# A recurrent mixer with its vector work reordered, and both output projections split into three products

### What is the reference?

```
for l in range(2):
    m = even_mixer(h) if l == 0 else odd_mixer(h)
    x = x + gate1 * m
    x = x + gate2 * ffn(modulate(x))       # l = 0: dense SwiGLU; l = 1: top-2 of 8 experts

def even_mixer(h):                         # Fourier mixer and neighbourhood attention
    return concat([fourier(h), attention(h)]) @ na_w_out      # (384 x 1024) @ (1024 x 1024)

def odd_mixer(h):                          # pooling mixer and bidirectional RWKV-7, 12 heads of 64
    proj = h @ rw_w_in
    c = pool_mix(proj[:, :256])
    d = rwkv7_bidir(centred_shift(proj[:, 256:]))
    return concat([c, d]) @ rw_w_out                          # (384 x 1024) @ (1024 x 1024)

# rwkv7_bidir, for each head and in both directions, one step of the scan:
sa = s @ kk_t
s  = s * w_t - outer(sa, kk_t * a_t) + outer(v_t, k_t)
o_t = s @ r_t
# then per head: (o - mean) * rsqrt(var + eps) * gn_w + gn_b, plus a bonus, times a gate
```

### Which lines change?

The output projection of each layer no longer multiplies f32 by f32. Weight and input are each split into a high part in fp32r (a copy by ScalarE) and a low part in fp32r (a subtraction by VectorE), and three products are summed: high by high, high by low, low by high. The loop over the eight weight row blocks becomes the outer one, so that all six result tiles finish in the last block. In layer 1 the first three row blocks of the weight are loaded during the recurrent mixer, into the buffer of its normalized input, once the last projection that reads it is done; the other five are loaded as before. The gated tiles get two buffers in place of six.

In the recurrent mixer VectorE's work for the next pair is cut into smaller parts and put between the two halves of the levels and between the steps of the chain; the previous pair's norm moves from levels 2 and 4 to the place behind the chain, and `os` moves ahead of the first mask of the next pair. The scan's output gets two buffers. The diff, cut to its core (the names that number the semaphores' steps are moved to match):

```diff
 def mixed_buffers(R, sb, l):
-    R.w_out, R.w_out_in = sb(f"w_out{l}", [P, KT, D]), [R.sem(f"w_out{l}_{q}") for q in range(4)]
-
-
-def mixed_loads(R, sp, w_out):
-    for q in range(4):
-        sp.dma_start(R.w_out[:, 2 * q:2 * q + 2, :], w_out[2 * q * P:(2 * q + 2) * P, :].rearrange("(k p) n -> p k n", p=P))\
-            .then_inc(R.w_out_in[q], 16)
+
+    R.w_out = sb(f"w_out{l}", [P, KT, D]) if l == 0 else sb(f"w_out{l}", [P, KT - 3, D])
+
+
+def w_out_rows(R, l, a, b):
+
+    if l == 0:
+        return R.w_out[:, a:b, :]
+    early = R.HT[:, :, :].rearrange("p k n -> p (k n)").rearrange("p (k n) -> p k n", n=D)
+    return early[:, a:b, :] if b <= 3 else R.w_out[:, a - 3:b - 3, :]
+
+
+def mixed_loads(R, q, l, which):
+    w_out = R.I[("na_w_out", "rw_w_out")[l]][0]
+    for n in which:
+        a, b = OUT_PIECES[l][n]
+        q.dma_start(w_out_rows(R, l, a, b), w_out[a * P:b * P, :].rearrange("(k p) n -> p k n", p=P)).then_inc(R.w_out_in[l][n], 16)
...
-        W, loaded = R.w_out, R.w_out_in
-        Y = sb(f"gated{l}", [P, 6, BANK])
-        done, gated = R.sem(f"mixed_done{l}"), R.sem(f"mixed_gated{l}")
+        row = lambda k: w_out_rows(R, l, k, k + 1).rearrange("p k n -> p (k n)")
+        landed = [R.w_out_in[l][next(i for i, (a, b) in enumerate(OUT_PIECES[l]) if a <= k < b)] for k in range(KT)]
...
-                for t in range(TT):
-                    for h in range(2):
-                        for k in range(KT):
-                            if t == 0 and h == 0 and k % 2 == 0:
-                                pe.wait_ge(loaded[k // 2], 16)
-                            mm = nc.tensor.matmul(R.B[2 * t + h][:, :], R.MT[:, k, t * P:(t + 1) * P], W[:, k, h * BANK:(h + 1) * BANK],
-                                                  start=(k == 0), stop=(k == KT - 1))
-                        mm.then_inc(done, 1)
+                for k in range(KT):
+                    s = k % OUT_SPLIT
+                    pe.wait_ge(w_low, k + 1)
+                    pe.wait_ge(m_low, k + 1)
+                    for u, (t, h) in enumerate(units):
+                        tok, cols = slice(t * P, (t + 1) * P), slice(h * BANK, (h + 1) * BANK)
+                        nc.tensor.matmul(R.B[u][:, :], MH[:, s, tok], WH[:, s, cols], start=(k == 0), stop=False)
+                        nc.tensor.matmul(R.B[u][:, :], MH[:, s, tok], WL[:, s, cols], start=False, stop=False)
+                        mm = nc.tensor.matmul(R.B[u][:, :], ML[:, s, tok], WH[:, s, cols], start=False, stop=(k == KT - 1))
+                        if k == KT - 1:
+                            mm.then_inc(done, 1)
+                        elif u == 5:
+                            mm.then_inc(w_used, 1)

             @block.scalar
             def _(act):
+                for k in range(KT):
+                    act.wait_ge(landed[k], 16)
+                    if k >= OUT_SPLIT:
+                        act.wait_ge(w_used, k - OUT_SPLIT + 1)
+                    nc.scalar.activation(WH[:, k % OUT_SPLIT, :], row(k), ACT.Copy).then_inc(w_high, 1)
+                    nc.scalar.activation(MH[:, k % OUT_SPLIT, :], R.MT[:, k, :], ACT.Copy).then_inc(m_high, 1)
                 tables_for(R, ACT.Sqrt, 1)

             @block.vector
             def _(dve):
-                for u in range(6):
-                    t, h = divmod(u, 2)
+                for k in range(KT):
+                    dve.wait_ge(w_high, k + 1)
+                    nc.vector.tensor_tensor(WL[:, k % OUT_SPLIT, :], row(k), WH[:, k % OUT_SPLIT, :], ALU.subtract).then_inc(w_low, 1)
+                    dve.wait_ge(m_high, k + 1)
+                    nc.vector.tensor_tensor(ML[:, k % OUT_SPLIT, :], R.MT[:, k, :], MH[:, k % OUT_SPLIT, :], ALU.subtract).then_inc(m_low, 1)
+                for u, (t, h) in enumerate(units):
                     dve.wait_ge(done, u + 1)
-                    nc.vector.tensor_tensor(Y[:, u, :], R.B[u][:, :], R.mix_gate[:, min(t, 1), h * BANK:(h + 1) * BANK], ALU.mult)\
+                    if u >= 2:
+                        dve.wait_ge(added, u - 1)
+                    nc.vector.tensor_tensor(Y[:, u % 2, :], R.B[u][:, :], R.mix_gate[:, min(t, 1), h * BANK:(h + 1) * BANK], ALU.mult)\
                         .then_inc(gated, 1)

             @block.gpsimd
             def _(pool):
-                for u in range(6):
-                    t, h = divmod(u, 2)
+                for u, (t, h) in enumerate(units):
                     x = R.X[:, t, h * BANK:(h + 1) * BANK]
                     pool.wait_ge(gated, u + 1)
-                    nc.gpsimd.tensor_tensor(x, x, Y[:, u, :], ALU.add)
+                    nc.gpsimd.tensor_tensor(x, x, Y[:, u % 2, :], ALU.add).then_inc(added, 1)
...
+                sp.wait_ge(projected, proj_at("v", LAST))
+                mixed_loads(R, sp, 1, (0,))
...
-                    if j:
-                        act.wait_ge(dve_done, dve_at(f"yn.{j - 1}"))
+                    if j >= 2:
+                        act.wait_ge(dve_done, dve_at(f"yn.{j - 2}"))
...
+                def in_level(l, x, j):
+
+                    if (l, x) == (0, "up"):
+                        log_sum(j, 0)
+                    elif (l, x) == (1, "xm"):
+                        log_sum(j, 1)
+                    elif (l, x) == (1, "up"):
+                        before_own(j)
+                    elif (l, x) == (2, "xm"):
+                        after_own(j)
+                    elif (l, x) == (2, "up"):
+                        backward(j)
+                    elif l == 3:
+                        key_norm(j, 0 if x == "xm" else 1)
+                    elif (l, x) == (4, "up"):
+                        keys(j)
...
+                        if j < LAST:
+                            between(2 * s, j + 1)
...
+                        if j < LAST:
+                            between(2 * s + 1, j + 1)
+                def between(gap, j):
+
+                    if gap == 1:
+                        operand(j, 0)
+                        operand(j, 1)
+                    elif gap in (2, 3):
+                        operand(j, gap)
+                    elif 4 <= gap < 7:
+                        shifted_values(j, gap - 4)
...
                             v.tensor_tensor(dst[:, t, :, :], dst[:, t, :, :], four(B[3 + t][:, 0:256]), ALU.add).then_inc(dve_done, dve_inc(f"up{l}_{t}.{j}"))
-                        if more and l == 0:
-                            log_sums(j + 1)
-                        if more and l == 1:
-                            before_and_after(j + 1)
-                        if l == 2 and j:
-                            out_norm(j - 1)
-                        if more and l == 2:
-                            backward(j + 1)
-                            key_norm(j + 1)
-                        if more and l == 3:
-                            keys(j + 1)
-                        if more and l == 4:
-                            operands(j + 1)
-                        if l == 4 and j:
-                            finished(j - 1)
+                        if more:
+                            in_level(l, "up", j + 1)
                     chains(j)
-                    if more:
-                        shifted_values(j + 1)
-                        first_inverse(0, j + 1)
+                    if j:
+                        out_norm(j - 1)
+                        finished(j - 1)
                     dve.wait_ge(pe_done, pe_at(f"out.{j}"))
                     dve.wait_ge(act_done, act_at(f"vu.{j}"))
-                    v.tensor_tensor(OS[:, :], OS[:, :], B[6][:, 0:TOK], ALU.add).then_inc(dve_done, dve_inc(f"os.{j}"))
+                    v.tensor_tensor(OSs[:, j % 2, :], OSs[:, j % 2, :], B[6][:, 0:TOK], ALU.add).then_inc(dve_done, dve_inc(f"os.{j}"))
+                    if more:
+                        first_inverse(0, j + 1)
...
```

More of the change, by code:

```diff
@@ L48 @@
 DENSE_RAW, DENSE_SPLIT, DENSE_DOWN = 4, 3, 3
+OUT_SPLIT = 2
 FFE = 1408
@@ L132, in build @@
         R.rows_cleared = R.sem("rows_cleared")
+        R.w_out_in = [[R.sem(f"w_out{l}_in{n}") for n in range(len(OUT_PIECES[l]))] for l in range(2)]
         R.x_loaded, R.mod_small = R.early_sem("x_loaded"), R.early_sem("mod_small_loaded")
@@ L413, in layer0 @@
                     fourier(R, ahead=first_pair)
-                    attention(R, ahead=lambda sp: mixed_loads(R, sp, R.I["na_w_out"][0]))
+                    attention(R, ahead=lambda sp: mixed_loads(R, sp, 0, range(4)))
                     def first_tiles(sp):
@@ L876, in mixed @@
     with stack:
-        W, loaded = R.w_out, R.w_out_in
-        Y = sb(f"gated{l}", [P, 6, BANK])
-        done, gated = R.sem(f"mixed_done{l}"), R.sem(f"mixed_gated{l}")
+        row = lambda k: w_out_rows(R, l, k, k + 1).rearrange("p k n -> p (k n)")
+        landed = [R.w_out_in[l][next(i for i, (a, b) in enumerate(OUT_PIECES[l]) if a <= k < b)] for k in range(KT)]
+        MH, ML = sb(f"mixed_high{l}", [P, OUT_SPLIT, TOK], F32R), sb(f"mixed_low{l}", [P, OUT_SPLIT, TOK], F32R)
```

(93 more changed lines are left out.)

17 lines of the change are left out of this document (10 added, 7 removed).

### Where does the old version spend its time?

How to read it: one execution, slowest core, us unless ns; L and a number is a source line. 1 busy time by engine, 2 the same in 40 slices (tenths; PEclk the granted TensorE clock), 3 DMA queues, 4 the chain that set the end, 5 groups by cost and what they waited for, 6 DMA issues and landing times. The chain is left out here.

```text
span 1815.1 us, 33539 instructions
## 1 busy us (share of the span) xinstructions
PE 1563.8 (86%) x13261; PEld 1229.5 (68%) x13261; DVE 1128.4 (62%) x1495; ACT 723.6 (40%) x1101; POOL 265.4 (15%) x276
## 2 busy tenths in 40 slices
PE   4779989799999987789898888868589999999982
PEld 1456665399999974476676767753468888888871
DVE  1158761279877612585856767641268889888884
ACT  3112222242332311441423415210267777877763
POOL 3400000142222110011101021001100111111111
PEclk8898997899999967899998989879589999999996
DMA  8794543088766204111010000020668999999984
GB/s 306 222 315 139 177 137 92 4 260 262 252 205 201 93 1 130 53 30 39 8 44 24 23 5 3 4 81 20 265 266 338 385 378 372 369 369 370 370 318 164
DMA packets 157576, 321.96 MB, mean 177 GB/s; under 512 B 13187, under 2 KB 104661, under 8 KB 151317
## 3 DMA queue, kind: packets, MB, share of 16 engines
q1 hardware_dynamic: 129750, 201.32, 31.0%
q0 software_dynamic: 26416, 114.28, 18.4%
q10 hardware_dynamic: 1296, 4.72, 0.6%
HBM read 299.15 MB, written 24.25 MB: 178 GB/s over the span
## 5 line engine op out<-in xcount | busy, mean ns | idle before, releaser
L2657 DVE TENSOR_TENSOR gate_up_low<-expert_gate_up,gate_up_high 128x1408 fp32r<-128x1408 f32 x147 | 231.5, 1622 | 17.9 <-ACT gate_up_high L2579 17.7
L2579 ACT ACTIVATE gate_up_high<-expert_gate_up 128x1408 fp32r<-128x1408 f32 x147 | 197.7, 1374 | 29.4 <-PE banks L2475 20.6
L2473 PE MATMUL banks<-gate_up_high,gathered_high 128*128 128x512 f32 (+1 forms) x432 | 165.9, 384 | 9.2 <-DVE gate_up_low L2657 9.2
L2475 PE MATMUL banks<-gate_up_high,gathered_low 128*128 128x512 f32 (+1 forms) x432 | 163.7, 379 | 0.0
L2474 PE MATMUL banks<-gate_up_low,gathered_high 128*128 128x512 f32 (+1 forms) x432 | 163.4, 378 | 0.0
L2653 DVE TENSOR_TENSOR down_low<-expert_down,down_high 128x1024 fp32r<-128x1024 f32 x99 | 118.7, 1223 | 51.5 <-ACT down_high L2572 51.2
L2572 ACT ACTIVATE down_high<-expert_down 128x1024 fp32r<-128x1024 f32 x99 | 102.2, 1052 | 75.6 <-PE banks L2475 61.2
L1137 DVE SCALAR_TENSOR_TENSOR mod_sums<-next_mod_w,silu_cond,mod_sums 128x2048 f32<-128x2048 f32 x48 | 125.4, 2659 | 7.0 <-DMA mod_sums<-in_mod_b 7.0
L1013 PE MATMUL banks<-ffn_in_high,gate_up_w_high 128*128 128x384 f32 x352 | 118.8, 337 | 5.0 <-DVE ffn_in_low L1118 4.1
L1015 PE MATMUL banks<-ffn_in_high,gate_up_w_low 128*128 128x384 f32 x352 | 118.4, 336 | 0.0
L1014 PE MATMUL banks<-ffn_in_low,gate_up_w_high 128*128 128x384 f32 x352 | 118.3, 336 | 0.0
(11 more groups left out here) (379 smaller groups left out, 3247.4 us busy)
## 6 DMA issues: line engine op xcount, KB each, us to landing
expert_gate_up<-in_moe_w_up SPq DMA_DIRECT2D x76, 704.0 KB, 8.0
expert_gate_up<-in_moe_w_gate SPq DMA_DIRECT2D x76, 704.0 KB, 7.8
expert_down<-in_moe_w_down POOLq DMA_DIRECT2D x99, 512.0 KB, 5.6
next_mod_w<-in_mod_w POOLq DMA_DIRECT2D x24, 1024.0 KB, 5.2
late_w<-in_mod_w POOLq DMA_DIRECT2D x16, 1024.0 KB, 5.2
gate_up_w<-in_ffn_w_gate SPq DMA_DIRECT2D x22, 512.0 KB, 6.1
gate_up_w<-in_ffn_w_up SPq DMA_DIRECT2D x22, 512.0 KB, 5.7
normed_by_channel<-in_ffn_w_down SPq DMA_DIRECT2D x22, 512.0 KB, 6.5
```

Source lines behind the costliest of these rows:

```text
L2473: nc.tensor.matmul(out, a[0], b[0], start=first, stop=False)
L2475: return nc.tensor.matmul(out, a[1], b[0], start=False, stop=last)
L2579: nc.scalar.activation(WH[:, u % SPLIT, :], raw[:, u % RAW, :], ACT.Copy).then_inc(high, 1)
L2657: v.tensor_tensor(WL[:, u % SPLIT, :], raw[:, u % RAW, :], WH[:, u % SPLIT, :], ALU.subtract).then_inc(low, 1)
```

### How long did it take before?

| | |
|---|---|
| median of three runs | 1813.3 us |
| the profiled execution | 1816.77 us, its span 1815.1 us |
| TensorE matmul busy | 1563.8 us (86%) |
| VectorE busy | 1128.4 us (62%) |
| ScalarE busy | 723.6 us (40%) |
| GpSimd busy | 265.4 us (15%) |
| granted TensorE clock, mean | 0.902 |
| the projection of layer 0 | from 304 us |
| the six turns of the recurrent mixer | about 790 to 1215 us |
| the projection of layer 1 | about 1215 to 1266 us |

### Did it help?

Run time went down by 2.6%.

The kernel after the change takes 1764.7 us (median of four runs, 1761.26 to 1766.47), the one before 1812.3 us in the same comparison: a ratio of 0.9736, 95% interval 0.9715 to 0.9757, some 47.5 us faster. The profiled execution took 1766.47 us.

What follows compares the result with a forecast made beforehand. TensorE was taken to set the projections' time, TensorE and VectorE in turns the recurrent mixer's. About 15 us saved in the projections and 25 us in the mixer gave 1773 us, range 1755 to 1793.

Steps and rivals of the forecast that it cites:

- two of its terms: The forecast's savings: about 15 us in both output projections together and 25 us in the recurrent mixer.
- the terms of the sum: Layer 0's projection: 41.4 us of products become about 31, head adds about 3, tail about 3; some 5 us left.
- the price of the products: Both projections: a split product costs half an f32 record, three halves replace two records, 41.4 us become about 31.
- The head: Start of a projection: the first low part must follow its high part, adding about 3 us.
- the tail: End of a projection: six tiles finish within some 3 us, GpSimd needs 1.26 us each, adding about 3 us.
- a wait of 11.1 us for the weight goes away: Layer 1's projection: this wait vanishes, perhaps half given back by a start at the lower clock; some 10 us there.
- The mixer was to give 25 us, 5 a turn: Recurrent mixer: operands and norm no longer delay the chain, norm fills VectorE's wait for scores; net 5 us a turn.
- The chain was to grow by some 2.5 us: Mixer's chain: its second gap gets two operands, some 2.5 us more than the gap holds.
- The way to a slower time: Mixer: chain some 6 us a turn longer, levels no shorter; 30 us lost against 15 won, 1828 us; slower 0.05.

### Why was the prediction right: the sum held, two of its terms did not?

The main cause of the 47.5 us is the new order of VectorE's work in the recurrent mixer. With the mixer's old order and the new projections the kernel took 1808.5 us, with both 1764.7 us: 44 us are the order's, 4 us the projections'. The prediction was 1773 us, 1755 to 1793 us: right in direction and range, but by two errors that partly cancelled, so that it came within 8 us of the result is in part luck.

**The projections were to give 15 us and gave 4.** Alone they gave a ratio of 0.9977, interval 0.9966 to 0.9989. By the stages of the two profiles layer 0 gained 0.3 us where 5 were expected (the terms of the sum give 4.4), layer 1 8.0 us where 10 were. The first step that failed is the price of the products, "about 31 us" a projection in place of 41.4 us. In layer 0 they took 35.5 us, from 304.3 us to about 339.8 us (the first tile done at 336.4 us and 15 more products of 0.2266 us). Two things were left out. First, TensorE has to wait 2.9 us for the first low part and idled 4.05 us before its first product; it then ran 5.3 us at a granted clock of 0.50, some 12 products of 0.43 us in place of 0.23 us, 2.5 us in all. Second, at a clock of 1.00 a split product of 512 columns steps by 0.2266 us and not by half of the f32 record's 0.43 us, 1.7 us over 144 products. The head (2.9 us for 3) and the tail (about 4.8 us behind the last product for 2.1 us before, where 3 more were expected) were sized rightly. So the split alone, in layer 0, gave nothing that shows.

The second step that failed is layer 1's: "a wait of 11.1 us for the weight goes away". Only 5.2 us of that wait lay behind the request for the weight. In the 5.9 us ahead of it the last pair's norm was finished, and there TensorE idles after the change as before: 8.87 us in all, 2.96 us of it behind the request. So the shorter wait gave 2.2 us and not 11. The rest is the products: 44.0 us before, with a start at the lower clock and a short second wait for the weight, and 35.5 us after, as in layer 0; the tail takes 2.7 us back. What the early load alone is worth was not tried.

**The mixer was to give 25 us, 5 a turn, and gave 44.** Turns 2 and 3 went from 78.3 us to 66.7 us. The mechanism was the predicted one as far as it went: VectorE's work held TensorE up less in the chain, where TensorE's waits for it went from 16.9 us to 6.0 us over the mixer, and VectorE's own wait for the scores went from 27.8 us to 1.6 us. The parts were tried one by one, each put back into the kernel after the change:

| put back alone | time, us (after: 1764.7) | turn 2, us (after: 66.7) |
|---|---|---|
| the operands ahead of the chain, in one block with the keys | 1787.5 | 72.6 |
| the previous pair's norm in levels 2 and 4 | 1775.5 | 69.2 |
| `os` behind the first mask | 1771.9 | 68.2 |
| the rest of the levels' work in whole parts | 1763.4 | 66.2 |

Taken from the kernel after, the operands are the largest part, 5.9 us a turn, and the norm adds 2.5 us; the prediction named both. `os`, the addition that the mean product of a turn's norm waits for, cost 1.5 us, and it did not name it. The three add up to 9.9 of 11.6 us; the last 1.7 us were not isolated.

These shares depend on where one starts. Seen from the kernel before, the norm seems the larger part: its turn 0, which has the operands ahead of the chain but no previous pair's norm, took 71.2 us, and turns 1 to 3, with the norm, took 77.2 to 78.4 us (69.5 us and 77.2 to 80.1 us in the other kernel with that mixer). Without the norm TensorE waited 0.42 us at the head of the chain, with it 3.21 us in turn 2; behind level 2 it waited 0.93 us without and 3.33 us with it. So the parts work together, and only their sum of 44 us is shown. The same holds for cutting the levels' work finer. With the norm elsewhere it gave nothing; but the wait of 3.33 us stood behind two whole reciprocals of 2.5 us each, and put back singly each left a wait under 1 us there. Two parts were never put back together.

**What was mis-sized is the clock.** The prediction counted waits and left out what a wait does to the work behind it. In turn 2 of the kernel before TensorE idled 9.1 us and was busy 69.2 us at a granted clock of 0.91; after, it idled 3.0 us and was busy 63.7 us at 1.00, for the same 1343 records. So about half of that turn's gain, 5.5 us, is the same work at full clock. The lower clock was granted in three stretches of the turn before, 13.6 us in all, each at a wait of TensorE (3.33, 3.21 and 1.89 us). At the head of the chain it can be seen singly: after an idle time of 3.2 us, four records of a projection took 2.43 us, later ones 1.56 us. That it is the idle time was shown for this wait by filling it; the other two were not filled. Four spare products, put into that wait in three turns of the kernel before, made the chain 13.7 us in place of 15.2 us and those turns 7.2 us shorter together, with more work in them. The Trainium skill, "TensorE: Matmul & The Clock Gate", section "HAM oscillation — how this bites in real kernels", describes a loop whose every pass starts at the lower clock because of the wait ahead of it; by that rule the spare products help, and the traces agree (granted clock 0.96 with them, 0.91 without, in turn 2).

**The chain was to grow by some 2.5 us and stayed at 15.0 us.** At full clock it takes 13.7 us; before, the lower clock had added 1.5 us. The operands themselves add nothing that shows: with the norm put back, and the four operands still in the chain, it took 13.7 us too, at a granted clock of 1.00. What made it 15.0 us after is GpSimd, for 0.8 us, and the chain's first step, for about 0.6 us: VectorE comes to it early and waits for TensorE. GpSimd's four operations start when the last key is done, and the end of them still runs beside `k_grown` after, which took 1.75 us; where they were over in time (the norm put back, the levels' work in whole parts) it took 0.95 us.

**What the prediction left out beside the clock is GpSimd.** In the kernel before its four operations ran beside the operands and the norm. There `beta` took 1.39 us, `k_grown` 2.57 us and the norm's next operation 1.42 us, where such operations took 0.95, 0.95 and 0.62 us away from GpSimd. An estimate from these rows: some 3 us of VectorE's 8.4 us ahead of the chain in turn 2, as much as TensorE's wait of 3.21 us behind them. With the operands put back `beta` took 2.61 us and `k_grown` 2.55 us, and with the norm put back two of its operations took 2.05 and 2.04 us. So a part of what the new order is worth may be that VectorE works less beside GpSimd; GpSimd's operations alone were not moved. The Trainium skill, "SBUF — State Buffer", section "SBUF: two separate sides", says that a VectorE operation with two inputs from SBUF and a GpSimd operation that reads SBUF lock each other out for a whole instruction; the durations agree, and no run here separates that rule from another form of sharing.

**The way to a slower time did not come about.** It wanted the chain longer by 6 us and the levels no shorter. The levels went from 37.7 us to 28.5 us: VectorE's work in them, and the lower clock at the wait that it made, had set them, not ScalarE's copies.

**What stays open.** Behind layer 1's projection the profile after is 7.3 us longer than the one before (556.2 us for 548.9 us), in a part that the change does not touch. In all profiles of this study that stretch took 548.9 and 550.2 us with the old projections and 550.6 to 556.2 us with the new ones (554.0 us with the projections alone). Whether that is the change's doing or scatter was not tried. It fits that the projections gained 8.3 us in their own stages and the kernel with them alone only 4.

### What carries over to other kernels?

When two engines take turns on a chain, place the side work of the faster one where it waits for the other anyway, not behind the step that the other waits for; once the large pieces are out, how finely the rest is cut may not matter. Putting parts back one by one shows what each costs from there and not how the gain divides, when several parts share one wait. Look what a third engine does beside the work before and after it is moved. Count a wait of TensorE together with the microseconds at half clock behind it: in turn 2 of this kernel that nearly doubled what the waits were worth (6.1 us of idle time and 5.5 us of slower work). And price a split of f32 into three products over the whole stage, with the first conversion, the low clock behind it and the last additions: here a saving of 10 us in the products on paper was 0.3 us in the stage.

### What did the hardware show that was not expected?

- More work made the kernel faster: four spare f32 products in a wait of TensorE, in each of three turns, and 7.2 us less in those turns.
- A split product in fp32r of 512 columns steps by 0.2266 us at a granted clock of 1.00, an f32 record by 0.43 us, of which each product has two. Three products cost 0.68 us against 0.86 us, and not three quarters of it.
- The same VectorE operation of 768 elements a partition took 0.95 us away from GpSimd's operations and 2.61 us beside them; GpSimd's own multiplication by a scalar took 1.24 us after and 2.73 us before.
